# Attention outputs mixed with the values as the stationary operand, two heads per PSUM bank, softmax weights scaled ahead of their transposes

**Profiler page.** The page is one execution under the profiler, slowest core; times in us unless marked ns, Lnnn a source line. Parts: engine busy times, 40 slices in busy tenths (PEclk is TensorE's granted clock), DMA queues, the critical chain, the costliest instruction groups (busy, mean ns, idle before and its releaser), DMA issues.

```text
span 3156.2 us, 34272 instructions
## 1 busy us (share of the span) xinstructions
PE 2839.1 (90%) x13075; PEld 2173.9 (69%) x13107; DVE 2036.7 (65%) x2734; ACT 1461.0 (46%) x1850; POOL 804.1 (25%) x264
## 2 busy tenths in 40 slices
PE   3986989799999999999999986978899988888998
PEld 1444764678888777877777764866677767766776
DVE  4235641689999999999888865276444434755443
ACT  1124230466777776776777653334234223433331
POOL 0202410235444445455445430000000200000002
PEclk7997558799999999999999997988899999989999
DMA  6112210578888888888999874212020222121111
GB/s 245 54 68 107 81 54 27 183 286 350 355 355 353 350 339 328 350 340 344 366 360 362 356 291 161 68 54 80 29 76 31 107 107 69 54 73 35 54 54 54
DMA packets 105531, 584.58 MB, mean 185 GB/s; under 512 B 7792, under 2 KB 19056, under 8 KB 78224
## 3 DMA queue, kind: packets, MB, share of 16 engines
q1 hardware_dynamic: 91952, 531.91, 43.4%
q0 software_dynamic: 11792, 41.57, 3.6%
q10 hardware_dynamic: 1616, 8.82, 0.7%
HBM read 565.49 MB, written 25.69 MB: 187 GB/s over the span
## 4 chain that ended last, share of the span: by engine, by line
PE 58%; DVE 24%; DMA 7%; issue 6%; ACT 5%; POOL 0%; ACTq 0%; DVEq 0%; SPq 0%; POOLq 0%
PE ps L150 55%; DVE t_wl L154 10%; DMA t_w<-in_exp_w_down 5%; DVE t_ms L158 2%; PE ps L2108 2%; ACT t_wh L170 1%; DVE t_xt L154 1%; DVE t_a L162 1%; DVE t_ac L154 1%; ACT L170 1%; DVE t_cst L154 1%; DVE t_s L154 1%; ACT t_a L170 1%; DVE t_s L2716 1%; DMA t_xT<-in_xT 1%
## 5 line engine op out<-in xcount | busy, mean ns | idle before, releaser
L150 PE MATMUL ps<-t_wh,t_xt 128*128 128x512 f32 x3168 | 1026.7, 401 | 31.5 <-DVE t_wl L154 20.9
L170 ACT ACTIVATE t_wh<-t_w 128x2048 fp32r<-128x2048 f32 x396 | 748.4, 1915 | 334.2 <-PE ps L150 152.3
L154 DVE TENSOR_TENSOR t_wl<-t_w,t_wh 128x2048 fp32r<-128x2048 f32 x330 | 782.3, 2431 | 116.4 <-ACT t_wh L170 116.3
L150 PEld LDWEIGHTS ps<-t_wh,t_xt 128*128 128x128 f32 x3168 | 601.0, 190 | 191.3 <-issue 35.2
L150 PE MATMUL ps<-t_wl,t_xt 128*128 128x512 f32 x1584 | 630.2, 398 | 0.0
L154 POOL TENSOR_TENSOR t_wl<-t_w,t_wh 128x2048 fp32r<-128x2048 f32 x66 | 353.4, 5354 | 373.6 <-ACT t_wh L170 373.6
L150 PE MATMUL ps<-t_hh,t_ph 128*128 128x512 f32 x800 | 333.0, 416 | 24.5 <-DVE t_hl L154 22.5
L150 PEld LDWEIGHTS ps<-t_wl,t_xt 128*128 128x128 f32 x1584 | 300.7, 190 | 70.1
L154 POOL TENSOR_TENSOR t_pl<-t_w,t_ph 128x1024 fp32r<-128x1024 f32 (+1 forms) x32 | 75.1, 2348 | 1053.1 <-ACT t_ph L170 1053.1
L150 PE MATMUL ps<-t_hl,t_ph 128*128 128x512 f32 x800 | 324.6, 406 | 0.0
L150 PE MATMUL ps<-t_hh,t_pl 128*128 128x512 f32 x800 | 322.9, 404 | 0.0
(11 more groups left out here) (369 smaller groups left out, 3844.3 us busy)
## 6 DMA issues: line engine op xcount, KB each, us to landing
t_w<-in_exp_w_up SPq DMA_DIRECT2D x132, 2048.0 KB, 8.3
t_w<-in_exp_w_down SPq DMA_DIRECT2D x66, 2048.0 KB, 9.1
t_w<-in_w_in SPq DMA_DIRECT2D x27, 2048.0 KB, 7.7
t_w<-in_ada_w SPq DMA_DIRECT2D x12, 2048.0 KB, 7.9
t_w<-in_w_out SPq DMA_DIRECT2D x6, 2048.0 KB, 7.7
t_yl<-yrd POOLq DMA_DIRECT2D x8, 1024.0 KB, 12.8
t_w<-in_cmp_w SPq DMA_DIRECT2D x4, 2048.0 KB, 7.8
xd<-t_xT ACTq DMA_DIRECT2D x2, 2048.0 KB, 6.3
```

The lines of the kernel that those rows point to most:

```text
L150: return e.matmul(out, lhsT, rhs, start=start, stop=stop, skip_group_check=True)
L154: return e.tensor_tensor(out, a, b, op)
L170: return e.activation(out, a, f, bias=bias, scale=scale, accum_out=acc)
```

**Starting point.**

| what | value |
|---|---|
| time, median of 3 (lowest to highest) | 3150.46 us (3150.43 to 3152.1) |
| the profiled execution's own time | 3158.03 us |
| its span | 3156.2 us |
| busy over the span: PE, PEld, DVE, ACT, POOL | 2839.1, 2173.9, 2036.7, 1461.0, 804.1 us |
| mean granted TensorE clock | 0.909 |
| 2100 to 2150 us (stick-breaking, first layer): PE, DVE, ACT busy, granted clock | 42.08, 37.02, 24.00 us, 0.93 |
| 2300 to 2400 us (softmax, first layer): PE, DVE, ACT busy, granted clock | 98.13, 45.03, 38.43 us, 1.00 |
| waits of PE, 2055 to 2215 us, for DVE L2741 (result to lY) | 9.6 us in 7 |
| waits of PE, 2215 to 2490 us, for ACT t_s L170 | 10.2 us in 12 |

**Task.**

```python
# both kinds, one head, one block of 128 queries i, keys 0 .. 128*(i+1)
scores = q_i @ k.T                       # [128, 128*(i+1)]
# stick-breaking attention (soft=False), 8 heads
w = sigmoid(scores) * reversed_exclusive_cumprod(sigmoid(-scores))
o = w @ v                                # [128, 64]
y_a = merge_heads(o) * silu(z_a)
# softmax attention (soft=True), 8 heads, two branches br (0 selected keys, 1 window) with their own k and v
w = exp(scores - max) ; s = sum(w)
o += gate[br] / s * (w @ v_br)           # added to the compressed branch's result
y_b = o * silu(z_b)
merged = sigmoid(g_a) * (y_a @ w_up_a) + sigmoid(g_b) * (y_b @ w_up_b)
```

**Change tried.** For each pair, the mix's operands are swapped: the values (64 columns) are stationary and the transposed weights (128 columns) move, the two heads of the pair write partitions 0 to 63 and 64 to 127 of one bank, block by block in turn, after both evictions. The result already stands with the features on the partitions. The outputs' transposes (`pe_put`) are gone; in the stick-breaking part one copy of 128x128 per pair goes straight into `zs`, and in the softmax part one add of 128x128 goes into `yn`. Since the token is now on the columns, the softmax weights can't be scaled at the end: `dve_weigh` scales each unit's rows by gate over sum in SBUF, after the exp and before the transposes. The compressed branch's mix is swapped in the same way, eight matmuls a block instead of two. The columns of two inputs are reordered on the host so that heads h and h+4 lie beside each other. (Some semaphore names move between the shared groups too.)

```diff
@@ -2055,7 +2055,7 @@
         return st[:, 64 + 4 * (u % 16):68 + 4 * (u % 16)]
 
     def l_prob(l, soft, u):
-        return ("l.exp" if soft else "l.pr"), l, soft, u
+        return ("l.ps" if soft else "l.pr"), l, soft, u
 
     def l_evict(l, soft, u):
         return ("l.ptV" if u % 2 else "l.ptA"), l, soft, u
@@ -2190,15 +2190,11 @@
             room(e, was)
             e.wait_ge(*on("l.cpq", l, i))
             e.wait_ge(*on("l.cv", l))
-            for x in range(2):
-                o = 256 * (i % 2) + 128 * x
-                ins = mm(e, b[:, 256 * x:256 * x + 256], F[3][:, o:o + 128], vcb[:, x, :], True, True)
+            for r in range(4):
+                for x in range(2):
+                    o = 256 * (i % 2) + 128 * x
+                    ins = mm(e, b[64 * x:64 * x + 64, blk_(r)], vcb[:, x, 64 * r:64 * r + 64], F[3][:, o:o + 128], True, True)
             ins.then_inc(up("l.cpv", l, i), 1)
-
-    def pe_put(e, l, soft, i):
-        y = yn[i] if soft else lY[i % 2]
-        last = ("l.fin", l, soft, 16 * i + 15 if soft else 8 * i + 7)
-        pe_turned(e, ("put", l, soft, i), ("l.y", l, soft, i), last, [y[:, blk_(k)] for k in range(4)], ("l.put", l, soft, i))
 
     def pe_attend(e, l, soft):
         for p in range(pairs(soft) + 2):
@@ -2207,23 +2203,30 @@
             mixed = (2 * p - 2, 2 * p - 1) if 1 <= p <= pairs(soft) else ()
             for u in mixed:
                 _, _, i, _ = unit(soft, u)
-                pe_turned(e, ("tn", l, soft, u), ("l.fin", l, soft, u), l_prob(l, soft, u),
+                until = l_evict(l, soft, u) if u % 2 else ("l.fin", l, soft, u)
+                pe_turned(e, ("tn", l, soft, u), until, l_prob(l, soft, u),
                           [lC[u % 4][:, blk_(k)] for k in range(i + 1)], ("l.turn", l, soft, u))
             for x in beside(soft, p, True):
                 pe_beside(e, l, *x)
-            for u in mixed:
-                _, _, i, val = unit(soft, u)
-                if not soft and u % 8 == 0:
-                    e.wait_ge(*on("l.sv", l, i))
-                e.wait_ge(*on(*l_evict(l, soft, u)))
-                for k in range(i + 1):
-                    ins = mm(e, pa.at(("tn", l, soft, u))[:, 0:64], lP[u % 2][:, blk_(k)], val(k), k == 0, k == i)
-                ins.then_inc(up("l.mix", l, soft, u), 1)
-            i = put_at(soft, p)
-            if i is not None:
-                pe_put(e, l, soft, i)
+            if mixed:
+                pe_two_turned(e, l, soft, mixed[0])
             for x in beside(soft, p, False):
                 pe_beside(e, l, *x)
+
+    def pe_two_turned(e, l, soft, u):
+
+        i = unit(soft, u)[2]
+        if not soft and u % 8 == 0:
+            e.wait_ge(*on("l.sv", l, i))
+        b = pa.at(("tn", l, soft, u))
+        for x in range(2):
+            e.wait_ge(*on(*l_evict(l, soft, u + x)))
+        for k in range(i + 1):
+            for x in range(2):
+                val = unit(soft, u + x)[3]
+                ins = mm(e, b[64 * x:64 * x + 64, 0:128], val(k), lP[x][:, blk_(k)], k == 0, k == i)
+                if k == i:
+                    ins.then_inc(up("l.mix", l, soft, u + x), 1)
 
     def pe_two_scores(e, l, soft, p):
         bs = []
@@ -2476,7 +2479,7 @@
                     act(e, sv[:, c, :], b, ACT.Copy).then_inc(up("l.sv", l, c), 1)
         act_attend(e, l, False)
         act_attend(e, l, True)
-        e.wait_ge(*on("l.y", l, True, NB - 1))
+        e.wait_ge(*on("l.y", l, NB - 1))
         e.wait_ge(*on("l.sbz2", l, 3))
         for k in range(8):
             act(e, hh[:, k, :], zs[:, k, :], ACT.Copy).then_inc(up("l.zh", l, k), 1)
@@ -2674,12 +2677,10 @@
             tt(e, pv, pv, bc(s2, 8, 32), ALU.mult).then_inc(up("l.cpp", l, i), 1)
         elif what == "cpc":
             i, = k
-            if i == 3:
-                e.wait_ge(*on("l.put", l, False, 2))
             e.wait_ge(*on("l.cpv", l, i))
             e.tensor_copy(yn[i][:, :], pa.at(("cpv", l, i))[:, :]).then_inc(up("l.yn", l, i), 1)
         elif what == "sbze":
-            e.wait_ge(*on("l.y", l, False, NB - 1))
+            e.wait_ge(*on("l.fin", l, False, 30))
             for c in range(4):
                 q = F[c % 2]
                 e.wait_ge(*on("l.sbt", l, c))
@@ -2687,19 +2688,17 @@
                 e.wait_ge(*on("l.sbz1", l, c))
                 stt(e, zs[:, c, :], q[:, :], 0.5, zs[:, c, :], ALU.mult, ALU.mult).then_inc(up("l.sbz2", l, c), 1)
 
-    def dve_put(e, l, soft, i):
-        bv = pa.at(("put", l, soft, i))[:, :].rearrange("p (m t) -> p m t", m=4)
-        zv = zs[:, 4 * soft:4 * soft + 4, blk_(i)]
-        e.wait_ge(*on("l.put", l, soft, i))
-        if soft:
-            e.wait_ge(*on("l.nz", l, 3))
-            tt(e, zv, bv, zv, ALU.mult).then_inc(up("l.y", l, soft, i), 1)
-        else:
-            e.tensor_copy(zv, bv).then_inc(up("l.y", l, soft, i), 1)
+    def dve_put(e, l, i):
+        e.wait_ge(*on("l.fin", l, True, 16 * i + 14))
+        e.wait_ge(*on("l.nz", l, 3))
+        zv = zs[:, 4:8, blk_(i)]
+        tt(e, zv, yn[i][:, :].rearrange("p (m t) -> p m t", m=4), zv, ALU.mult).then_inc(up("l.y", l, i), 1)
 
     def dve_attend(e, l, soft):
         for p in range(pairs(soft) + 2):
             now = (2 * p, 2 * p + 1) if p < pairs(soft) else ()
+            if soft and 1 <= p <= pairs(soft):
+                dve_weigh(e, l, p - 1)
             if soft:
                 for u in now:
                     w = 128 * (u // 16) + 128
@@ -2723,40 +2722,42 @@
             if 1 <= p <= pairs(soft):
                 dve_mixed(e, l, soft, p - 1)
             i = put_at(soft, p)
-            if i is not None:
-                dve_put(e, l, soft, i)
+            if soft and i is not None:
+                dve_put(e, l, i)
             for x in beside(soft, p, False):
                 dve_beside(e, l, *x)
 
     def dve_mixed(e, l, soft, p):
 
         us = (2 * p, 2 * p + 1)
-        bs = [pa.at(("tn", l, soft, u))[:, 0:64] for u in us]
+        for u in us:
+            e.wait_ge(*on("l.mix", l, soft, u))
+        b = pa.at(("tn", l, soft, us[0]))[:, 0:128]
         if not soft:
-            for u, b in zip(us, bs):
-                i, h = divmod(u, 8)
-                if h == 0 and i >= 2:
-                    e.wait_ge(*on("l.put", l, soft, i - 2))
-                e.wait_ge(*on("l.mix", l, soft, u))
-                e.tensor_copy(lY[i % 2][:, 64 * h:64 * h + 64], b).then_inc(up("l.fin", l, soft, u), 1)
+            i, h = divmod(us[0], 8)
+            e.tensor_copy(zs[:, h // 2, blk_(i)], b).then_inc(up("l.fin", l, soft, us[0]), 1)
             return
         i, r = divmod(us[0], 16)
-        br = r // 8
+        e.wait_ge(*(on("l.fin", l, soft, us[0] - 8) if r // 8 else on("l.yn", l, i)))
+        o = yn[i][:, blk_(soft_head(us[0]))]
+        tt(e, o, b, o, ALU.add).then_inc(up("l.fin", l, soft, us[0]), 1)
+
+    def dve_weigh(e, l, p):
+
+        us = (2 * p, 2 * p + 1)
+        i, r = divmod(us[0], 16)
+        br, w = r // 8, 128 * i + 128
         s = st[:, 64 + 4 * (us[0] % 16):72 + 4 * (us[0] % 16)].rearrange("p (x c) -> p x c", x=2)
         gv = gates[:, i, 8 + 8 * br:16 + 8 * br].rearrange("p (x j) -> p x j", x=2)[:, :, soft_head(us[0])]
-        e.wait_ge(*on("l.exp", l, soft, us[1]))
+        e.wait_ge(*on("l.kwg", l, i))
+        e.wait_ge(*on("l.exp", l, True, us[1]))
         e.reciprocal(s[:, :, 2], s[:, :, 1]).then_inc(v.up(), 1)
         e.wait_ge(*v.last())
         tt(e, s[:, :, 3], s[:, :, 2], gv, ALU.mult).then_inc(v.up(), 1)
         e.wait_ge(*v.last())
-        e.wait_ge(*on("l.yn", l, i))
-        for x, (u, b) in enumerate(zip(us, bs)):
-            if br:
-                e.wait_ge(*on("l.fin", l, soft, u - 8))
-            e.wait_ge(*on("l.mix", l, soft, u))
-            n = soft_head(u)
-            o = yn[i][:, 64 * n:64 * n + 64]
-            stt(e, o, b, s[:, x, 3:4], o, ALU.mult, ALU.add).then_inc(up("l.fin", l, soft, u), 1)
+        for x, u in enumerate(us):
+            c = lC[u % 4]
+            ts(e, c[:, 0:w], c[:, 0:w], s[:, x, 3:4], ALU.mult).then_inc(up("l.ps", l, True, u), 1)
 
     def dve_layer(e, l):
         if l == 0:
@@ -3054,6 +3055,10 @@
         arrays[n] = i[n][0]
     for n in _WHOLE:
         arrays[n] = i[n]
+
+    order = np.arange(512).reshape(2, 4, 64).transpose(1, 0, 2).reshape(512)
+    arrays["w_in_2"] = np.concatenate([i["w_in_2"][:, :, :3352], i["w_in_2"][:, :, 3352 + order], i["w_in_2"][:, :, 3864:]], 2)
+    arrays["w_up_b_2"] = np.ascontiguousarray(i["w_up_b_2"][:, order, :])
     return arrays
 
 
```

More of the change, by code:

```diff
@@ L51 @@
         "a.lg", "a.gate", "a.kt", "a.kv", "a.yt", "a.out", "m.lg", "m.pos", "m.gmt", "m.row", "m.cb",
-        "l.cm", "l.czt", "l.ck", "l.ct", "l.cvm", "l.cp", "l.cpt", "l.cpv", "l.nqt", "l.kt", "l.put",
+        "l.cm", "l.czt", "l.ck", "l.ct", "l.cvm", "l.cp", "l.cpt", "l.cpv", "l.nqt", "l.kt",
         "l.pos", "l.sum"
@@ L67 @@
```

(2 more changed lines are left out.)

**Effect.** New time over old: 1.007, so slower.

| kernel | time, median of 3 | range | ratio to the kernel before (95% interval) |
|---|---|---|---|
| before | 3150.46 us | 3150.43 to 3152.1 | 1 |
| after | 3173.75 us | 3171.64 to 3174.0 | 1.007 (1.0047 to 1.0093) |

The change makes the kernel 23.3 us slower. The profiled execution has a span of 3169.8 us against 3156.2. Over the span TensorE is busy 2797.0 us instead of 2839.1 and VectorE 2049.5 instead of 2036.7. So TensorE has 42.1 us less to do, and the kernel is still longer.

The account below looks back on a forecast made before the run. TensorE was taken to bound the kernel in both layers' attention, nearly always busy in the softmax part, less in the stick-breaking part. 3150 us less 62 saved plus 36 added gave 3124 us, range 3097 to 3154.

Parts of the forecast that it names:

- The two heads overlap in the two column halves: Mixes of both parts: the heads' column halves run at once, about 60 ns a record, 960 records saving roughly 50 us.
- Two scalings at 512 columns: Softmax part, VectorE: multiplying the weights by gate over sum, estimated at 0.4 us each, under the 0.68 us copy.
- The strongest way to the other side: Mixes: column halves don't overlap, a record keeps 107 ns, the kernel takes 3167 us; chance of slower 0.13.
- the price of the scaling: Softmax part: VectorE's added work between previous result and next transposes shows some 0.35 us in 64 pairs, +22 us.
- The plain chain result, scaling, transposes: Softmax pairs: VectorE's scaling follows the previous pair's result; scores cover 1.13 us at four blocks, some 0.35 us shows.
- the gain, 62 us less 14 us for the wait for both evictions: Whole kernel: savings of 50 us (mixes), 7 us (output transposes), 5 us (waits around them), against +14 us of eviction waits.
- the 5 us of waits: Both parts: waits around the 64 removed output transposes, perhaps 5 us saved beside the transposes' own 7 us.
- The saving per record: Mixes: about 60 ns a record instead of 114 ns, over 960 records roughly 50 us saved.
- The wait for both evictions: 24 pairs with no projection beside them: the mix waits for both evictions, another 0.6 us each, +14 us.

**Why the prediction was wrong.**

**The main cause.** The prediction was 3124 us, and the kernel took 3173.75 us, 23.3 us more than before. The change is a gain of 25 us and a loss of 46 to 50 us. The loss is the scaling of the softmax weights on VectorE, which stands in front of the transposes and, in VectorE's order, behind the previous pair's result and behind side work. Added alone to the kernel before it took the kernel from 3156.08 to 3202.32 us (+46.2). Moved in the changed kernel to a place where a projection covers it, with the same instructions, it gave 3126.29 us, 26.4 us under the kernel before. Left out altogether it gave 3127.51 us, 25.2 us under. The cost is thus one of place, not of VectorE's time. That two of these runs come near the predicted 3124 us is no merit of it: the prediction had a larger gain and a scaling that costs 22 us.

**What held.** The two heads overlap in the two column halves: the records of a mix went from 114 to 53 ns each, where about 60 was forecast. Two scalings at 512 columns took 0.88 us, where 0.8 was estimated. The strongest way to the other side was named wrongly: it was to be column halves that don't overlap, with 3167 us. The kernel came out slower although they overlap.

**First step that failed: the price of the scaling, 0.35 us in each of 64 pairs, +22 us.** It measured +46.2 us alone. The estimate let the scaling start as soon as the previous pair's result was there, and put what else stands ahead of it in VectorE's order at nothing. VectorE works in its written order, and in several pairs the compressed branch's copy, its softmax or a gate's multiplication stands in between. At pair 8 the transposes waited 3.35 us, and the projection's 24 matmuls, which used to run beside that softmax, stood behind them; the granted clock over the pair was 0.73 instead of 1.00. That pair grew from 7.37 to 12.75 us, in each layer. With the scaling put ahead of the side work alone the kernel took 3154.42 us, which makes the side work's part 21.5 us by the medians and 19.3 us in the softmax parts of the traces. The plain chain result, scaling, transposes, the only thing that the prediction priced, is 17.3 us in the softmax parts, 0.27 us a pair, so this term by itself was about right. The rest of the loss, 7 us with the scaling alone and 13 us where it was moved, lies outside the softmax parts, in stretches with the same instructions, and stays open.

**Second step that failed: the gain, 62 us less 14 us for the wait for both evictions, that is 48 us.** Without the scaling it measured 25.2 us, 14.1 of it in the stick-breaking part, where the prediction's terms make some 23 (320 records at 54 ns, 32 transposes, half of the 5 us of waits). The saving per record was right, and it is not what the kernel gets. Beside a projection the distance of two pairs without the scaling was shorter than before by 0.72 us at four blocks, 0.50 at three, 0.27 at two and 0.04 at one, where 60 ns instead of 114 make 0.86, 0.65, 0.43 and 0.22. A constant of about 0.15 us a pair is missing; against the 53 ns measured it is 0.20 to 0.26 us. The timeline shows where, at four blocks. Before, the mix's first weight load of 128 columns began together with the last matmul of the projection:

```profile
2431.68 0.39 PE L150 MATMUL ps<-t_hh,t_pl 128*128 128x512 f32 x1
2431.68 1.98 PEld L150 LDWEIGHTS ps<-t_nv,t_s 128*128 128x128 f32 x16
```

After, the first load of 64 columns starts 0.32 us behind that matmul's start (2432.60 to 2432.92), and the mix with it, where the mix used to start 0.23 us behind it (2431.91). And the loads stand idle 0.17 us before the next scores. That is 0.26 us together. The Trainium skill, "TensorE: Matmul & The Clock Gate", Part 3, lists that a weight load overlaps with matmuls in flight only when the row groups differ. The trace agrees with it for the column-half load and not for the full-width load, which did overlap on the same rows; the same part also lets a load into a background weight buffer go ahead. Over 96 pairs the 0.15 us are an estimate of 14 us of the 23 that are missing, read only beside projections. No run separates this gap from the rest.

**The wait for both evictions** came as forecast: with nothing beside the pair the mix started 0.8 us later behind the mask matmul at four blocks (2.30 against 1.47 us), where 0.6 was put, and the waits for evictions in the first softmax part grew from 12.7 to 19.5 us without the scaling, so by some 14 us in both layers. The faster mix makes up for it and no more: such a pair took 4.38 us instead of 4.46, so in these 12 pairs of each layer the swap is worth next to nothing. The Trainium skill, "TensorEngine Tiling (Array Packing)", "PSUM Bottleneck", says that tiling speeds up TensorE but not the emptying of PSUM; the trace agrees, with VectorE's eviction at four blocks at 0.68 us before and after.

**The sum** with sizes measured in runs of their own, the gain without the scaling and the scaling alone: 3150.5 - 25.2 + 46.2 = 3171.5 us, against 3173.75 measured. How much of the loss is the lower clock and how much the waits themselves is not separated.

**What to carry to other kernels.**

An operation put in front of a TensorE instruction has to be priced at its place in its engine's order, by all that stands ahead of it there, not by its own length; look for a place where it is ready and TensorE is busy with something long, here the same pair's projection. A wait that gets a new name need not be a new wait: compare the whole distance from one repetition to the next, here pair by pair, with and without work beside it. A faster matmul is worth its saving only where TensorE is what the stage waits for. A merged wait (both halves before either is used) gives up an overlap that the separate ones had.

**What the runs showed of the hardware.**

Two column halves of fp32 matmuls, 64 stationary and 128 moving columns, go at 53 ns a record at a granted clock of 1.00, where one of 128 stationary and 64 moving columns takes 114 ns. Behind the projection's 128x512 matmuls (`t_hh`, `t_pl`) the first 64-column weight load stood idle 0.35 us at all 46 places in the kernel after, where the 128-column load stood 0.04 us before; behind the group, before the next scores, it was 0.17 us in most pairs, where it had been 0.07. At pair 8 the granted clock fell to the lower level at about 2270.9 us, as TensorE came to stand after 6.1 us of small matmuls with waits between them, and rose at about 2277.7 us, 3.5 us after the transposes and the projection had begun.
